# Four feed-forwards instead of two with a 512-column matmul operand, its halves joined by ScalarE and VectorE, and SBUF buffers placed on multiples of 512 bytes

### What is the reference?

```python
def causal_dwconv(x, w):
    S = x.shape[1]
    xp = jnp.pad(x, ((0, 0), (CONV_WIDTH - 1, 0), (0, 0)))
    y = xp[:, 0:S] * w[0]
    for j in range(1, CONV_WIDTH):
        y = y + xp[:, j:j + S] * w[j]
    return y

def conv_ffn(h, w_up, w_conv, w_down):      # feed-forwards 0 and 1
    gu = causal_dwconv(h @ w_up, w_conv)
    g, u = jnp.split(gu, 2, axis=-1)
    return (jax.nn.silu(g) * u) @ w_down

def swiglu(x, w_gate, w_up, w_down):        # feed-forwards 2 and 3
    return (jax.nn.silu(x @ w_gate) * (x @ w_up)) @ w_down
```

### Which lines change?

Feed-forwards 0 and 1 take the blocks of 16 matmuls too. The two halves of a bank are joined there in two steps: ScalarE copies the second half from PSUM to SBUF (`low_half`, into a part of XN), and VectorE adds the first half to that copy in SBUF (`wide_sum`, the new branch); both steps of the convolution then read the sum in SBUF. Two chunks of two banks go round in place of four of one. The order of the steps around a chunk is changed: the join of chunk n comes before the product or silu of chunk n-1, and the taps of n after the next weight chunk.

The buffers start at a multiple of 512 bytes instead of 64, and their order is changed so that every operand of a matmul does; the constants are reordered for it, and the identity is used from them without the copy that ScalarE made.

```diff
@@ -93,7 +93,7 @@
 
 
 
-WIDE = ("ffn2", "ffn3")
+WIDE = HEADED
 
 
 def f_chunk(stage, n):
@@ -111,8 +111,8 @@
 
 CST = {}
 _n = 0
-for _name, _cols in (("ident", 128), ("gain", 8), ("uo", 256), ("gt", 128), ("mask", 256), ("rope", 128),
-                     ("rope2", 64), ("cnt", 64)):
+for _name, _cols in (("uo", 256), ("gt", 128), ("mask", 256), ("rope", 128), ("rope2", 64), ("cnt", 64),
+                     ("ident", 128), ("gain", 8)):
     CST[_name] = _n
     _n += _cols
 NCST = _n
@@ -141,6 +141,7 @@
     return c
 
 
+ALIGN = 512
 WARM_START, WARM_BETWEEN = 25, 0
 ALPHA = float((2 * 2) ** 0.25)
 RMS_EPS, LN_EPS = 1e-6, 1e-5
@@ -273,14 +274,20 @@
         done = (0, 1, 2) if n == 2 else (n,)
         for m in done:
             name = "product" if m % 2 else "silu"
-            out += [("conv", q, m)] * (q < 2) + [("wide", q, m)] * (q >= 2 and m > 1) + [("pump",)] * (m == n) + [(name, q, m // 2)]
+            if q >= 2:
+                out += [("wide", q, m)] * (m > 1) + [("pump",)] * (m == n) + [(name, q, m // 2)]
+        if q < 2:
+            late = lambda m: ("product" if m % 2 else "silu", q, m // 2)
+            if n == 2:
+                out += [("conv", q, 0), ("conv", q, 1), late(0), late(1)]
+            out += [("wide", q, n)] + [late(n - 1)] * (n > 2) + [("pump",), ("conv", q, n)] + [late(n)] * (n == 21)
     for kt in range(22 - 2 * LAST[f"down{q}"]):
         out += [("t", f"down{q}", kt, 0), ("t", f"down{q}", kt, 1)] + [("pump",)] * (kt % 2)
     return out + end_steps(f"down{q}", b)
 
 
 def all_steps():
-    out = [("warmup", WARM_START), ("square", 0), ("square", 1), ("identity",), ("scaled0", 0, 0), ("turn0", 0, 0),
+    out = [("warmup", WARM_START), ("square", 0), ("square", 1), ("scaled0", 0, 0), ("turn0", 0, 0),
            ("scaled0", 1, 0), ("full", 0, 0), ("turn0", 1, 0), ("full", 1, 0), ("scaled0", 0, 1), ("turn0", 0, 1),
            ("scaled0", 1, 1), ("turn0", 1, 1), ("first", 0), ("whi", 0), ("full", 0, 1), ("first", 1), ("full", 1, 1),
            ("turned0", 0, 1), ("turned0", 1, 1), ("rest", 0, 0, 1), ("wlo", 0), ("rest", 0, 1, 1),
@@ -392,7 +399,7 @@
     area_at = lambda at: Area(nc, at, limit, names)
 
 
-    fixed = area_at((nc.sbuf_base + 63) // 64 * 64)
+    fixed = area_at((nc.sbuf_base + ALIGN - 1) // ALIGN * ALIGN)
     wraw = fixed.take([128, NRAW, CW])
     wh = fixed.take([128, NHI, CW], F32R)
     wl = fixed.take([128, NLO, CW], F32R)
@@ -401,21 +408,19 @@
     xt_at = fixed.at
     XT = fixed.take([128, 8, 2, S], F32R)
     XTh, XTl = XT[:, :, 0, :], XT[:, :, 1, :]
-    vecs = fixed.take([128, NVEC])
-    cs_at = fixed.at
-    cs = fixed.take([128, NCST])
-    identr = area_at(cs_at + 4 * CST["ident"]).take([128, 128], F32R)
-    sm = fixed.take([128, 56])
     grow_at = fixed.at
     grow = fixed.take([128, 1024])
     brow_at = fixed.at
     brow = fixed.take([128, 1024])
+    cs = fixed.take([128, NCST])
+    vecs = fixed.take([128, NVEC])
+    sm = fixed.take([128, 56])
     st = fixed.take([128, 64])
     mhalf = fixed.take([128, 2])
-    mix_base = fixed.at
+    mix_base = (fixed.at + ALIGN - 1) // ALIGN * ALIGN
     ps = ctx.enter_context(nc.psum_tensor("ps", [128, 8, 512], F32))
 
-    ident = identr[:].bitcast(F32)
+    ident = cs[:, CST["ident"]:CST["ident"] + 128]
     UO = cs[:, CST["uo"]:CST["uo"] + 256]
     U = cs[:, CST["uo"]:CST["uo"] + 128]
     GT = cs[:, CST["gt"]:CST["gt"] + 128]
@@ -483,9 +488,9 @@
     fk, fc, fc2 = early.take([40, S]), early.take([8, S]), early.take([8, S])
     vm, vf = area.take([128, 2, 512]), area.take([128, 2, 512])
     qh, kh = area.take([66, 8, S]), area.take([66, 8, S])
+    odd_mem = (area.take([128, 4, 384]), area.take([128, 4, 384]), area.take([128, 4, 8]))
     lf = area.take([128, 16])
     f_soft = [area.take([128, 16]) for _ in range(5)]
-    odd_mem = (area.take([128, 4, 384]), area.take([128, 4, 384]), area.take([128, 4, 8]))
     turned_at = area_at(xt_at)
     qmT, kmT = turned_at.take([96, 8, S]), turned_at.take([96, 8, S])
     Mo_h, Mo_l = odd_q.take([128, 4, S], F32R), odd_q.take([128, 4, S], F32R)
...
@@ -586,14 +591,14 @@
         return 16 * (b if b < 5 else 2 * b - 4)
 
     def wide_at(q, n):
-        return s_wide, 20 * (q - 2) + n - 1
+        return s_wide, 20 * q + n - 1
 
     def ffn_read(q, n):
 
+        if n > 1:
+            return wide_at(q, n)
         if q < 2:
             return s_cv, 22 * q + n + 1
-        if n > 1:
-            return wide_at(q, n)
         return (s_pr if n % 2 else s_silu), 11 * q + n // 2 + 1
 
     def sc_read(n):
@@ -610,7 +615,7 @@
             return (5, 3, 2, 3, 2)[n]
         if n < 2:
             return 2 + n
-        return 4 + (2 * (n % 2) if stage in WIDE else (n - 2) % 4)
+        return 4 + 2 * (n % 2)
 
     def f_bank_free(stage, n):
         if stage == "sc":
@@ -621,17 +626,17 @@
         if stage == "odd":
             return ((s_xl, xl_at(6, 0, 1)), (s_lrms, 2), (s_lrms, 1), (s_qc, 1), (s_kc, 1))[n]
         q = int(stage[3])
-        if stage in WIDE:
-            return (s_xl, xl_at(NORM_BEFORE[q], n - 2, 1)) if n < 4 else wide_at(q, n - 2)
-        if n < 6:
-            return s_xl, xl_at(NORM_BEFORE[q], (n - 2) // 2, n % 2)
-        return ffn_read(q, n - 4)
+        return (s_xl, xl_at(NORM_BEFORE[q], n - 2, 1)) if n < 4 else wide_at(q, n - 2)
 
     def f_done(stage, n):
 
         if stage[:3] == "ffn" and n < 2:
             return s_headt, HEAD_AT[stage]
         return s_f, F_AT[stage, n]
+
+    def conv_in(q, n):
+
+        return ps[:, f_bank(f"ffn{q}", n), :] if n < 2 else XN[:, 1, half_of(n % 2)]
 
     def head_copied(stage, t):
         return s_headc, HEAD_AT[stage] - 1 + t
...
@@ -1175,11 +1180,18 @@
 
         def ffn_conv(q, n):
             k, dst = n // 2 % 2, yu if n % 2 else yg
+            act.wait_ge(*(f_done(f"ffn{q}", n) if n < 2 else wide_at(q, n)))
+            if n >= 4:
+                act.wait_ge(*((s_hl, 11 * q + n // 2 - 1) if n % 2 else (s_silu, 11 * q + n // 2 - 1)))
+            first_tap(dst[:, k, :], conv_in(q, n), "ffn_w_conv",
+                      132 * q + 22 * (n % 2) + 2 * (n // 2) + 2 * 44, s_tap)
+
+        def low_half(q, n):
+            bank = f_bank(f"ffn{q}", n)
             act.wait_ge(*f_done(f"ffn{q}", n))
             if n >= 4:
-                act.wait_ge(*((s_hl, 11 * q + n // 2 - 1) if n % 2 else (s_silu, 11 * q + n // 2 - 1)))
-            first_tap(dst[:, k, :], ps[:, f_bank(f"ffn{q}", n), :], "ffn_w_conv",
-                      132 * q + 22 * (n % 2) + 2 * (n // 2) + 2 * 44, s_tap)
+                act.wait_ge(s_cv, 22 * q + n - 1)
+            copy(conv_in(q, n).rearrange("p (a s) -> p a s", a=2), ps[:, bank:bank + 2, S:2 * S]).then_inc(s_half_out, 1)
 
         def silu(q, m):
             k = m % 2
@@ -1374,9 +1386,6 @@
                     activation(cy[:, 0, 0:128], Mh[:, 0, 0:128].bitcast(F32), ACT.Square)
             elif kind == "vectors":
                 act.wait_ge(s_vec, 16)
-            elif kind == "identity":
-                act.wait_ge(s_id, 16)
-                copy(identr[:], cs[:, CST["ident"]:CST["ident"] + 128]).then_inc(s_ident, 1)
             elif kind == "add":
                 if k[0] < 5:
                     squared(*k)
@@ -1418,6 +1427,8 @@
                 m = k[0]
                 act.wait_ge(s_sc_p, m + 1)
                 copy(pair(Mh, m), prod[:, m % 2, :]).then_inc(s_sc_h, 1)
+            elif kind == "wide" and k[0] < 2:
+                low_half(*k)
             elif kind == "conv":
                 ffn_conv(*k)
             elif kind == "silu":
@@ -1556,6 +1567,11 @@
             m, stage = n // 2, f"ffn{q}"
             bank, dst = f_bank(stage, n), (yu if n % 2 else yg)[:, m % 2, :]
             dve.wait_ge(*f_done(stage, n))
+            if q < 2:
+                u = conv_in(q, n).rearrange("p (a s) -> p a s", a=2)
+                dve.wait_ge(s_half_out, 20 * q + n - 1)
+                tt(u, ps[:, bank:bank + 2, 0:S], u, ALU.add).then_inc(s_wide, 1)
+                return
             if m >= 2:
                 dve.wait_ge(*((s_hl, 11 * q + m - 1) if n % 2 else (s_silu, 11 * q + m - 1)))
             halves = ps[:, bank:bank + 2, :].rearrange("p a (c s) -> p a s c", c=2)
@@ -1831,7 +1847,7 @@
             elif kind == "conv":
                 q, n = k
                 dst = (yu if n % 2 else yg)[:, n // 2 % 2, :]
-                other_taps(dst, ps[:, f_bank(f"ffn{q}", n), :], "ffn_w_conv", 132 * q + 22 * (n % 2) + 2 * (n // 2),
+                other_taps(dst, conv_in(q, n), "ffn_w_conv", 132 * q + 22 * (n % 2) + 2 * (n // 2),
                            44, 3, (s_tap, 44 * q + 2 * n + 2), s_cv)
             elif kind == "product":
                 product(*k)
@@ -1973,7 +1989,8 @@
 
         dma(X[:, 0, :], x_in[0, tok(0), :]).then_inc(s_x[0], 16)
         dma(X[:, 1, :], x_in[0, tok(1), :]).then_inc(s_x[1], 16)
-        dma(cs[:, 0:136], cst[:, 0:136]).then_inc(s_id, 16)
+        first = slice(CST["ident"], NCST)
```

(11 more changed lines are left out.)

### What does the profiler show before the change?

The page is one execution under the profiler, slowest core; times in us unless marked ns, Lnnn a source line. Parts: engine busy times, 40 slices in busy tenths (PEclk is TensorE's granted clock), DMA queues, the critical chain, the costliest instruction groups (busy, mean ns, idle before and its releaser), DMA issues.

```text
span 1243.1 us, 18247 instructions
## 1 busy us (share of the span) xinstructions
PE 1229.6 (99%) x7551; PEld 1080.4 (87%) x7551; DVE 853.1 (69%) x1165; ACT 623.4 (50%) x780; POOL 63.7 (5%) x84
## 2 busy tenths in 40 slices
PE   9999999999999999999999999999999999999997
PEld 9998999888777999988898888888879977888886
DVE  6756878647776787764676787776467567867644
ACT  6445655434556665543575535444327673644430
POOL 0000000000000000000007400000011001000000
PEclk9999999999999999999999999999999999999999
DMA  9655455554543455554542347555426342755530
GB/s 356 238 193 186 170 179 194 203 173 171 183 148 112 163 204 174 193 199 164 186 161 103 136 176 263 172 201 181 175 102 245 113 170 70 269 183 190 186 119 34
DMA packets 32370, 218.73 MB, mean 176 GB/s; under 512 B 3728, under 2 KB 4000, under 8 KB 7328
## 3 DMA queue, kind: packets, MB, share of 16 engines
q1 hardware_dynamic: 30560, 211.28, 47.7%
q0 software_dynamic: 1728, 6.29, 1.5%
HBM read 216.49 MB, written 1.05 MB: 175 GB/s over the span
## 4 chain that ended last, share of the span: by engine, by line
PE 94%; DVE 2%; ACT 1%; POOL 1%; DMA 1%; issue 0%; SPq 0%; DVEq 0%; POOLq 0%; ACTq 0%
PE ps L902 41%; PE ps L829 11%; PE ps L837 9%; PE ps L838 9%; PE ps L841 9%; PE ps L830 6%; PE ps L831 2%; PE ps L945 1%; PE ps L918 1%; PE ps L955 1%; PE ps L972 1%; POOL t L1937 1%; PE ps L1024 0%; PE ps L877 0%; DVE t L1455 0%; PE ps L1038 0%
## 5 line engine op out<-in xcount | busy, mean ns | idle before, releaser
L902 PE MATMUL ps<-t,t 128*128 128x512 f32 (+2 forms) x2280 | 547.3, 394 | 0.0
L1455 DVE TENSOR_TENSOR t<-t,t 128x2048 fp32r<-128x2048 f32 (+1 forms) x199 | 450.1, 2272 | 121.8 <-PE ps L902 105.4
L902 PEld LDWEIGHTS ps<-t,t 128*128 128x128 f32 x2280 | 416.6, 188 | 90.6 <-issue 1.4
L1154 ACT CAST t<-t 128x2048 fp32r<-128x2048 f32 (+1 forms) x199 | 375.9, 1898 | 228.5 <-PE ps L902 126.2
L837 PE MATMUL ps<-t,t 128*128 128x256 f32 x1008 | 254.7, 285 | 0.0
L838 PE MATMUL ps<-t,t 128*128 128x256 f32 x1008 | 253.6, 284 | 0.0
L829 PE MATMUL ps<-t,t 128*128 128x512 f32 x560 | 201.1, 398 | 0.0
L837 PEld LDWEIGHTS ps<-t,t 128*128 128x128 f32 x1008 | 194.1, 193 | 0.4 <-issue 0.2
L838 PEld LDWEIGHTS ps<-t,t 128*128 128x128 f32 x1008 | 194.2, 193 | 0.2
L830 PE MATMUL ps<-t,t 128*128 128x256 f32 x640 | 166.6, 281 | 0.0
L841 PE MATMUL ps<-t,t 128*128 128x256 f32 x1008 | 162.4, 283 | 0.0
(11 more groups left out here) (209 smaller groups left out, 793.1 us busy)
## 6 DMA issues: line engine op xcount, KB each, us to landing
t<-in_wts SPq DMA_DIRECT2D x195, 1024.0 KB, 4.9
t<-in_rows POOLq DMA_DIRECT2D x12, 512.0 KB, 4.7
t<-in_wts SPq DMA_DIRECT2D x4, 512.0 KB, 5.4
t<-in_wts SPq DMA_DIRECT2D x2, 768.0 KB, 4.6
t<-in_x_in SPq DMA_DIRECT2D x2, 512.0 KB, 4.1
out<-t SPq DMA_DIRECT2D x4, 256.0 KB, 2.1
t<-in_cst SPq DMA_DIRECT2D x1, 448.0 KB, 13.2
t<-in_pw SPq DMA_DIRECT2D x1, 256.0 KB, 2.7
```

Source lines behind the costliest of these rows:

```text
L902: ins = mm(ps[:, t_bank(stage, t, j), 0:c1 - c0], a, w[:, k, c0:c1], start=kt == 0 and part == 0, stop=kt == KTS[stage] - 1 and part == 2)
L1154: copy(wh[:, k, 0:w], wraw[:, r, 0:w]).then_inc(s_hi, 1)
L1455: tt(wl[:, k, 0:w], wraw[:, r, 0:w], wh[:, h, 0:w].bitcast(F32), ALU.subtract).then_inc(s_lo, 1)
```

### What were the times without the change?

| | us |
|---|---|
| median of three executions | 1242.99 |
| lowest and highest | 1242.82, 1245.94 |
| the profiled execution | 1244.43 |
| span of its profile | 1243.1 |
| TensorE (PE) matmuls busy | 1229.6 (99%) |
| VectorE (DVE) busy | 853.1 (69%) |
| ScalarE (ACT) busy | 623.4 (50%) |
| chain that ended last: PE | 94% |

### Faster or slower?

The edit saved 1.1% of the run time.

The changed kernel takes 1229.87 us (median of four, 1229.85 to 1229.98) against 1243.05 us for the kernel before beside it. The ratio is 0.9889, with a 95% interval of 0.9872 to 0.9906, so the kernel is 13.2 us or 1.1% faster.

A forecast was written before the change was run, and what follows sets the result against it. The prediction took TensorE as the limit: 7 us off through the 512-column operand, cut to some 2 to 5 us by VectorE, with alignment unpriced and only stretching the range, gave 1238 us, range 1219 to 1247.

The forecast's parts named there:

- for the alignment no row gives a price: All matmul operands: 512-byte alignment left unpriced; reading only 1% faster would bring another 12 us, so the range is long there.
- Everywhere: All matmuls: the 512-byte rule reaches every operand and TensorE's pace is the limit throughout; 1% faster reading gives 12 us.
- The term for the 512-column operand: Gate and up projections of feed-forwards 0 and 1: 0.09 us off each of 80 blocks, 7 us, if TensorE stays the limit.
- VectorE becomes the limit, and some 2 to 5 us are left: Changed projections: VectorE needs 11.3 to 11.6 us a pair of chunks, leaving 2 to 5 us of gain over 20 pairs.
- the wait for ScalarE's first taps in the odd chunks: Changed projections: first taps wait for the new add, behind a weight copy; 0.1 to 0.4 us more waiting in odd chunks.
- The other side, slower at 1250 us through waits of 0.5 us a pair: Changed projections: ScalarE-VectorE waits add 0.5 us to each of 20 pairs, TensorE waits for banks; 1250 us; chance of slower 0.19.

### Why was the prediction right in direction and wrong in size?

The prediction was 1238 us in a range of 1219 to 1247; the kernel took 1229.87 us. It forecast 5 us of gain and 13.2 came. The 5 us were to come from the 512-column operand alone, which brought 4.4 to 4.8 us. That these two are close is luck: the forecast took 7 us from TensorE, which was too much, and then 2 us off for VectorE, of which nothing was lost.

**The main cause is that the operand that TensorE loads and the one that it streams now start at the same distance from a multiple of 512 bytes.** With the new places of the buffers alone, the kernel took 1234.35 us for 1242.81, 8.5 us of the 13.2. The 258 matmuls of a down projection take 58.65 us where they took 60.35, and the 2,184 matmuls of that form 523.6 for 531.6. It is the relative start that counts: with every buffer moved up by 64 bytes, so that nothing lies on a multiple of 512 any more, the kernel took 1229.78 us; with only the feed-forwards' own buffers moved by 32, 64 or 128 bytes, so that the hidden activations no longer match the weights, it took 1236.39, 1236.68 and 1236.48 us. What makes unequal offsets slow inside the chip stays open.

**The step that failed most: "for the alignment no row gives a price".** The prediction kept it out of the sum and only stretched the range for it, on the thought that aligned operands might be read 1% faster everywhere. The trace of before had the price, though it could not say that the places were the reason. One source line (L902), one shape (512 columns), one clock, and two paces from start to start: 0.228 us in a row of 90 matmuls that load from x's buffer (20.67 us long), and 0.233 us in a row of 258 that load from the mixers' and feed-forwards' area (60.35 us long). The groups by line average the two to one mean. Had the difference of 5.4 ns been multiplied with the 4 x 264 matmuls of the down projections, there would have been some 6 us in the sum; 8.0 were measured over all matmuls of this form. "Everywhere" was wrong too: the gate and up projections gained nothing from the new places. They stayed at 115.6 us with the places changed alone, since their weights and x had matched before, both 128 bytes off.

**The term for the 512-column operand was mis-sized.** The prediction took 0.09 us a block off 80 blocks, 7 us, by dividing 286 matmuls in 50 us by 16. A window counts instructions that reach in from either side, and each matmul is 0.3 to 0.4 us long at starts 0.12 to 0.24 us apart, so two to three too many were counted. The 115.6 us also hold 0.36 us of transposes, which that window did not. Read from the first to the last start, a feed-forward's 40 blocks took 115.6 us before and 113.2 us now: 0.06 us a block and 4.8 us in all. With the new operand alone the kernel took 1238.37 us, 4.4 us less.

**"VectorE becomes the limit, and some 2 to 5 us are left" was half right.** Its pace was forecast at 11.3 to 11.6 us a pair of chunks and is 11.34; the wait for ScalarE's first taps in the odd chunks was forecast at 0.1 to 0.4 us and is 0.51. (By its own numbers, a pair of 11.3 to 11.6 us for 11.56 would have left 5 us or nothing on 20 pairs, and not 2 to 5.) VectorE has none of its idle time before the new add, in any of its 40 occurrences:

```profile
L1573 DVE TENSOR_TENSOR t<-ps,t x40: 681/684/687, 124.3 to 532.7; 128x512 f32<-128x512 f32 x40
its engine sat idle before it (us, times) until:
```

Yet nothing of TensorE's gain was lost, as the projections take 113.2 us here and in the feed-forward without a convolution. The step from "VectorE is slower" to "TensorE waits" left out the store between them. The matmuls of a chunk need the banks of the chunk before last. VectorE starts its add 2.1 to 2.6 us after the odd chunks are done, and frees their banks before TensorE wants them, 2.7 us early at first and 2.2 us early at the end. Being 0.05 us a pair slower, it has used up about 0.5 us of that slack in ten pairs.

**The other side, slower at 1250 us through waits of 0.5 us a pair, did not come** for the same reason: TensorE has no wait in those projections at all. Its working, 0.5 us on each of 20 pairs, gives 10 us and so 1253 us.

### What carries over to other kernels?

Where long rows of matmuls set the pace, place the operand that is loaded and the one that is streamed at the same offset modulo 512 bytes; multiples of 512 are one way to do it. This is shown for the shape and type of this kernel alone, with 128 x 128 loaded and 512 columns streamed of float32 that is read in one pass. Before forecasting a change of addresses, divide the length of several long matmul rows by their number, for each pair of buffers and not for each source line: two paces in one line are a price to put into the sum. And when an engine's sum comes out slightly above the limiting engine's, count the slack in buffers between them: the deficit times the number of rounds must first use it up.

### What did the runs show of the hardware?

In the down projections' rows, a matmul of 512 columns behind a weight load of 128 starts 227 ns after the one before where both operands have the same offset modulo 512 bytes, and 233 ns after it where the offsets differ by 32, 64 or 128 bytes; the four down projections alone lose 6.5 to 6.8 us. The granted clock was 1.0 in both. Short rows of 12 to 23 such matmuls between other work take 231 to 245 ns each in both kernels, so the 227 ns are not reached there. The mechanism behind it, such as two reads that meet in the same piece of memory, was not looked at.

The Trainium skill, "SBUF — State Buffer", section "A bandwidth-pool intuition that's wrong (but worth ruling out)", names a second, independent read port of TensorE for weight loads. Here the pace of loads and matmuls together depends on how the two operands lie to each other, 58.65 us against 60.35 us for 258 matmuls, so the two streams are not wholly independent; at which point they meet, the runs do not show. The Trainium skill, "TensorE: Matmul & The Clock Gate", section "Back-to-back issue gap", says that the spacing in a stream of loads and matmuls is set by both, and gives 512 / 2.4 + 2.5, about 216 ns, for a matmul by itself; by that the best pace in this kernel, 227 ns, is still 11 ns above the matmul's own. The same section of the Trainium skill puts a sustained stream of 512 columns at about 131 ns a matmul; no row here comes near it, and for this kernel the measured 227 ns decides.

A small side effect showed in the state-space mixer. Where TensorE waited 1.5 us for GpSimd, the granted clock was 0.50 for 3.4 us soon after and the mean of 20 us around it was 0.91, and in the changed kernel, with 0.6 us of waiting, it was 1.00. With the new operand alone the wait was 1.5 us and the clock 0.50 again; in each of the six profiles with the new places the wait was 0.6 us. Why the places shorten this wait was not looked into.
